# Block-recursive branch projections of a hybrid trunk layer: how weight sums, products and operand differences are made

## What was changed

Three parts, all in this stage. (1) A weight sum is now a transfer that adds the next weight block from memory to the block in on-chip memory (`accum_op=ALU.add`), issued by GpSimd; GpSimd's `tensor_tensor` additions and differences are gone. (2) The products of neighbouring column steps are interleaved by a list, `MIXED_ORDER`; keeps, combinations and gate products follow the list. (3) The branch outputs stay as plain f32 (`o_raw`, `ob_raw`) until their differences are made, each by one VectorE instruction; only then are the three plain blocks of a branch split. Eight gate loads are split in two groups, the last head's transposed probabilities use another pair of PSUM banks, and the order in which the output projection's first chunks are split and the merged rows are turned is changed.

```diff
-NG, YC = 4, 14
-MIXED = NG * YC
+NG = 4
+MIXED_ORDER = [(0, 0), (1, 0), (0, 1), (0, 5), (0, 2), (0, 3), (0, 4)]
+for n in range(1, NG):
+    MIXED_ORDER += [(n, 1), (n - 1, 6), (n, 2), (n, 5), (n, 3)] + ([(n + 1, 0)] if n + 1 < NG else []) + [(n, 4)]
+MIXED_ORDER += [(NG - 1, 6)]
+MIXED = 2 * len(MIXED_ORDER)
...
 def mixed_step(i):
-    n, r = divmod(i, YC)
-    return n, r // 2, r % 2
+    return (*MIXED_ORDER[i // 2], i % 2)
...
+        TOTAL_ADDS = [(0, 1), (1, 1), (0, 2), (0, 6), (1, 2), (1, 6), (2, 1), (2, 2), (2, 6), (3, 1), (3, 2), (3, 6)]
...
-            def sum_blocks(o, other, waits):
-                for semaphore, count in waits:
-                    pool.wait_ge(semaphore, count)
-                pool.tensor_tensor(o[:, :], o[:, :], other[:, :], ALU.add).then_inc(S("m_summed"), 1)
...
+            def add_total(n, p):
                 for c in range(2):
+                    chain = S(f"m_added{c}")
+                    earlier = total_added(n, p) - 16
+                    used, name = {1: (0, "12"), 2: (1, "22"), 6: (2, "21")}[p]
+                    pool.wait_ge(f_lo_ready, mixed_at(n, used) + c + 1)
+                    if earlier:
+                        pool.wait_ge(chain, earlier)
+                    dst = m_tot[n % 2][c][:, :].rearrange("p (k n) -> p k n", n=512)
+                    pool.dma_start(dst, mixed_block(n, name, c), accum_op=ALU.add).then_inc(chain, 16)
+
+            def add_low(n):
+                pool.wait_ge(S("m_low_in"), 32 * (n + 1))
                 for c in range(2):
+                    dst = m_low[c][:, :].rearrange("p (k n) -> p k n", n=512)
+                    pool.dma_start(dst, mixed_block(n, "22", c), accum_op=ALU.add).then_inc(S("m_low_added"), 16)
+
+            for n, p in TOTAL_ADDS:
+                add_total(n, p)
+                if (n, p) == (1, 1) or n and p == 2:
+                    add_low(n if p == 2 else 0)
...
-            def sw_out_high(j):
+            def sw_out(j):
                 act.wait_ge(S("sw_o_done"), j + 1)
-                act.activation(ob_hi[:, j], bank[5], ACT.Copy).then_inc(S("o_hi_ready"), 1)
+                act.activation(ob_raw[:, j], bank[5], ACT.Copy).then_inc(S("o_hi_ready"), 1)
...
-            def mixed_difference(o, one, other, signal):
-                (hi1, lo1), (hi2, lo2) = plain(one), plain(other)
-                link(dve.tensor_tensor(o[:, :, :], hi1, hi2, ALU.subtract))
-                link(dve.tensor_tensor(o[:, :, :], o[:, :, :], lo1, ALU.add))
-                dve.tensor_tensor(o[:, :, :], o[:, :, :], lo2, ALU.subtract).then_inc(S(signal), 1)
...
+            def mixed_difference(side, p):
+                r11, r12, r21, r22 = ((AR11, AR12, AR21, AR22), (BR11, BR12, BR21, BR22))[side]
+                raw = SUM_RAW[side]
+                one, other = ((r21, r22), (r11, raw[0]), (r12, raw[1]), (r11, r21))[p - 1]
...
+                dve.tensor_tensor(raw[p - 1], one, other, ALU.subtract).then_inc(S("m_raw"), 1)
...
+            def plain_low(side, x):
+                hi, lo = PLAIN_SPLIT[side][x]
...
+                dve.tensor_tensor(lo, PLAIN_RAW[side][x], hi.bitcast(F32), ALU.subtract).then_inc(S("o_split"), 1)
```

More of the change, by code:

```diff
@@ L220, in build_trunk @@
         o_lo = at("o_lo", 112 * KB, [P, HEADS, T], F32R)
+        o_raw = at("o_raw", 112 * KB, [P, HEADS, T], F32)
+        o_dead = at("o_dead", 96 * KB, [P, HEADS, T], F32)
         ob_hi = at("ob_hi", 64 * KB, [P, HEADS, T], F32R)
         ob_lo = at("ob_lo", 80 * KB, [P, HEADS, T], F32R)
+        ob_raw = at("ob_raw", 80 * KB, [P, HEADS, T], F32)
+        oa_sums = [at(f"oa_sums{x}", off * KB, [P, 4, 2 * P], F32) for x, off in enumerate((64, 68, 76, 72))]
         w_raw = at("w_raw", 128 * KB, [P, RING, CK * P], F32)
@@ L311, in build_trunk, with block, quarters @@
         pos_i = at("pos_i", SCR + 6 * KB, [P, T], I32)
-        def halves(hi, lo, t, k):
-            return hi[:, 4 * k:4 * k + 4, t * 2 * P:(t + 1) * 2 * P], lo[:, 4 * k:4 * k + 4, t * 2 * P:(t + 1) * 2 * P]
+        def block(o, t, k):
+            return o[:, 4 * k:4 * k + 4, t * 2 * P:(t + 1) * 2 * P]
+        def quarters(o):
+            return [block(o, t, k) for t in range(2) for k in range(2)]
         def mixed_sum(name, hi, lo):
             return (at(name + "_hi", hi, [P, 4, 2 * P], F32R)[:, :, :], at(name + "_lo", lo, [P, 4, 2 * P], F32R)[:, :, :])
-        OA11, OA12, OA21, OA22 = [halves(o_hi, o_lo, t, k) for t in range(2) for k in range(2)]
@@ L320, in build_trunk @@
-        OB11, OB12, OB21, OB22 = [halves(ob_hi, ob_lo, t, k) for t in range(2) for k in range(2)]
+        AH11, AH12, AH21, AH22 = quarters(o_hi)
+        AL11, AL12, AL21, AL22 = quarters(o_lo)
+        AR11, AR12, AR21, AR22 = quarters(o_raw)
+        BH11, BH12, BH21, BH22 = quarters(ob_hi)
+        BL11, BL12, BL21, BL22 = quarters(ob_lo)
+        BR11, BR12, BR21, BR22 = quarters(ob_raw)
         MS1, MSQ = mixed_sum("ms1", 32 * KB, 36 * KB), mixed_sum("msq", 40 * KB, 44 * KB)
         MS4, MS3 = mixed_sum("ms4", SCR + 4 * KB, SCR), mixed_sum("ms3", SCR + 8 * KB, SCR + 12 * KB)
-        MIXED_STAT = ((OA11, MS1, MSQ, MS4, MS3, OA12, OA22), (OB11, OA21, OA11, OA12, OA22, OB12, OB22))
@@ L324, in build_trunk @@
[L324 to L330, removed]
+        SUM_RAW = ([s[:, :, :] for s in oa_sums], (AR21, quarters(o_dead)[2], AR12, AR22))
@@ new lines, in build_trunk @@
+        SUM_SPLIT = ((MS1, MSQ, MS4, MS3), ((AL11, AL21), (AH11, AH21), (AH12, AL12), (AH22, AL22)))
+        PLAIN_RAW = ((AR11, AR22, AR12), (BR11, BR22, BR12))
+        PLAIN_SPLIT = (((AH11, AH21), (AH22, AL22), (AH12, AL12)), ((BH11, BH21), (BH22, BL22), (BH12, BL12)))
+        MIXED_STAT = [(PLAIN_SPLIT[x][0], *SUM_SPLIT[x], PLAIN_SPLIT[x][2], PLAIN_SPLIT[x][1]) for x in range(2)]
+        m_tot = [[at(f"m_tot{x}{c}", off + 4 * KB * c, [P, 2 * 512], F32) for c in range(2)] for x, off in enumerate((128 * KB, 48 * KB))]
@@ L331, in build_trunk @@
+        m_low = [at(f"m_low{c}", (136 + 4 * c) * KB, [P, 2 * 512], F32) for c in range(2)]
+        m_b22 = [at(f"m_b22{c}", SCR + (16 + 4 * c) * KB, [P, 2 * 512], F32) for c in range(2)]
         m_b21 = [at(f"m_b21{c}", (56 + 4 * c) * KB, [P, 2 * 512], F32) for c in range(2)]
@@ L598, in mixed_at @@
         def mixed_at(n, p):
-            return FRONT + YC * n + 2 * p
+            return FRONT + 2 * MIXED_ORDER.index((n, p))
         def mixed_block(n, name, c):
@@ L607, in mixed_source, with total_added, mixed_kept, mixed_made @@
             n, p, c = mixed_step(i)
-            return m_b22[c] if p in (3, 4) else m_b21[c] if p == 5 else m_tot[n % 2][c]
+            return {3: m_b22, 4: m_low, 5: m_b21}.get(p, m_tot[n % 2])[c]
+        TOTAL_ADDS = [(0, 1), (1, 1), (0, 2), (0, 6), (1, 2), (1, 6), (2, 1), (2, 2), (2, 6), (3, 1), (3, 2), (3, 6)]
+        def total_added(n, p):
+            return 16 * (TOTAL_ADDS.index((n, p)) + 1)
+        def mixed_kept(n, name):
+            return 3 * (NF + n) + ("11", "22", "12").index(name) + 1
+        def mixed_made(n, name):
+            return 3 * (NF + n) + ("11", "12", "22").index(name) + 1
+        def mixed_gated(n, name):
+            return 4 * n + ("11", "12", "22", "21").index(name) + 1
+        O_B = 3
+        PLAINS = 6
+        HIGHS = O_B + HEADS + 3
         def mixed_pair(n):
@@ L821, in gate_block @@
                 return gate_dram[n // 2][t0:t0 + 2, :, c0:c0 + 512].rearrange("t p d -> p t d")
[L823 to L826, removed]
+            G_ORDER = ("11", "12", "22", "21")
+            for c in range(2):
+                sp.wait_ge(w_lo_ready, C_XQ - RING + c + 1)
+                mixed_load(0, "11", c)
+            sp.wait_ge(chunk_done, C_XQ - 1)
+            for c in range(2):
+                mixed_load(1, "11", c)
+            for c in range(2):
+                sp.wait_ge(w_lo_ready, C_XQ - RING + 2 + c + 1)
+                mixed_load(0, "12", c)
             sp.wait_ge(chunk_done, C_XQ)
-            for name in ("22", "21"):
-                for c in range(2):
-                    mixed_load(0, name, c)
+            for c in range(2):
+                mixed_load(0, "21", c)
             for name in ("11", "12", "21", "22"):
                 sp.wait_ge(S(STORES[name]), front_stored(NF - 1))
-            for n in range(2):
-                for name in V_ORDER:
-                    sp.dma_start(mixed_rows(n, name), gate_block(n, name)).then_inc(S("gate_in"), 16)
+            for name in G_ORDER:
+                sp.dma_start(mixed_rows(0, name), gate_block(0, name)).then_inc(S("gate_b_in0"), 16)
             sp.wait_ge(S("sw_o_done"), HEADS)
             for c in range(2):
-                mixed_load(1, "11", c)
+                mixed_load(0, "22", c)
+            for name in G_ORDER:
+                sp.dma_start(mixed_rows(1, name), gate_block(1, name)).then_inc(S("gate_b_in1"), 16)
             def gate_b_load(x):
@@ L845, in gate_b_load, with mixed_reload @@
                     sp.wait_ge(S("m_gated"), 8 + x - 1)
```

(184 more changed lines are left out.)

213 lines of the change are left out of this document (85 added, 128 removed).

## The computation

```python
def reference(x, ...):                       # x: (1, 512, 2048) f32
    h = rmsnorm(x, norm_mix[l])
    q_a, f_a, i_a, g_a, q_b, k_b, v_b, gate_a, gate_b = jnp.split(h @ w_in[l], IN_OFFSETS, axis=-1)
    o_a = hgrn2_mixer(q_a, f_a, i_a, g_a, ...)     # (1, 512, 1024)
    o_b = swa_mixer(q_b, k_b, v_b, ...)            # (1, 512, 1024)
    y_a = o_a @ w_proj_a[l]                        # w_proj_a, w_proj_b: (1024, 2048)
    y_b = o_b @ w_proj_b[l]
    merged = jax.nn.sigmoid(gate_a) * y_a + jax.nn.sigmoid(gate_b) * y_b
    x = x + merged @ w_out[l]
    ...                                            # cross-attention, SwiGLU, final norm
```

## Where the time went without the edit

| | |
|---|---|
| median of 3 runs | 2767.75 us |
| profiled execution | 2767.32 us, span 2765.4 us |
| TensorE busy | 2670.8 us (97%) |
| VectorE busy | 1884.8 us (68%) |
| ScalarE busy | 1370.6 us (50%) |
| GpSimd busy | 623.1 us (23%) |
| stage 953 to 1176 us: TensorE, VectorE, ScalarE, GpSimd busy | 182.85, 198.66, 86.50, 123.28 us |

### One profiled run, no edit

How to read it: one execution, slowest core, us unless ns; L and a number is a source line. 1 busy time by engine, 2 the same in 40 slices (tenths; PEclk the granted TensorE clock), 3 DMA queues, 4 the chain that set the end, 5 groups by cost and what they waited for, 6 DMA issues and landing times.

```text
span 2765.4 us, 33259 instructions
## 1 busy us (share of the span) xinstructions
PE 2670.8 (97%) x12726; PEld 2206.5 (80%) x12726; DVE 1884.8 (68%) x2128; ACT 1370.6 (50%) x1692; POOL 623.1 (23%) x400
## 2 busy tenths in 40 slices
PE   8999999999999887979999999999999999999998
PEld 7888888788887765767877888888888888888887
DVE  5855555677746789868737666655556667678787
ACT  6544444555545543444546544444444445544446
POOL 7121111000022357412043111111222111221311
PEclk9999999999999989999999999999999999999999
DMA  8788778323232422377428787778787787888985
GB/s 278 197 204 199 193 190 185 103 84 87 80 91 62 138 77 84 115 179 185 130 98 206 178 197 171 172 175 177 172 176 167 176 197 207 205 200 222 205 213 135
DMA packets 314976, 450.01 MB, mean 163 GB/s; under 512 B 30328, under 2 KB 139216, under 8 KB 312272
## 3 DMA queue, kind: packets, MB, share of 16 engines
q1 hardware_dynamic: 231936, 288.33, 32.7%
q0 software_dynamic: 79968, 154.16, 32.4%
q10 hardware_dynamic: 2928, 5.56, 0.6%
HBM read 413.65 MB, written 34.34 MB: 162 GB/s over the span
## 4 chain that ended last, share of the span: by engine, by line
PE 73%; issue 11%; DVE 6%; POOL 5%; DMA 3%; ACT 2%; SPq 0%; POOLq 0%; ACTq 0%; DVEq 0%
PE psum L1182 13%; PE psum L1184 13%; PE psum L1183 13%; PE psum L1604 8%; PE psum L1606 8%; PE psum L1605 8%; PE psum L1315 2%; PE psum L1316 2%; PE psum L1317 2%; DMA f_raw<-in_w_down 2%; DVE m_lo L3177 1%; POOL w_lo L1028 1%; POOL f_raw L1155 1%; PE psum L1365 1%; PE psum L1857 1%
## 5 line engine op out<-in xcount | busy, mean ns | idle before, releaser
L3507 DVE TENSOR_TENSOR f_lo<-f_raw,f_hi 128x1024 fp32r<-128x1024 f32 x458 | 559.3, 1224 | 398.8 <-ACT f_hi L2547 397.8
L2547 ACT ACTIVATE f_hi<-f_raw 128x1024 fp32r<-128x1024 f32 x460 | 486.7, 1060 | 621.5 <-PE psum L1606 310.2
L1136 POOL DMA_DIRECT2D f_raw<-in_w_up x132 | 159.0, 1205 | 662.3 <-DVE f_lo L3507 653.8
L2868 DVE TENSOR_TENSOR fr_lo<-fr_raw,fr_hi 128x1024 fp32r<-128x1024 f32 x140 | 171.3, 1225 | 159.2 <-ACT fr_hi L2021 159.2
L1028 POOL TENSOR_TENSOR w_lo<-w_raw,w_hi 128x1024 fp32r<-128x1024 f32 x55 | 136.1, 2490 | 547.4 <-ACT w_hi L1947 546.8
L2021 ACT ACTIVATE fr_hi<-fr_raw 128x1024 fp32r<-128x1024 f32 x140 | 148.3, 1061 | 200.0 <-PE psum L1317 100.6
L1182 PE MATMUL psum<-op_hi,w_lo 128*128 128x512 f32 x576 | 235.9, 410 | 8.2 <-POOL w_lo L1028 8.2
L1183 PE MATMUL psum<-op_lo,w_hi 128*128 128x512 f32 x576 | 226.7, 394 | 0.0
L1184 PE MATMUL psum<-op_hi,w_hi 128*128 128x512 f32 x576 | 226.6, 393 | 0.0
L1155 POOL DMA_DIRECT2D f_raw<-in_w_down x70 | 85.9, 1432 | 286.2 <-DVE f_lo L3507 283.6
L1040 POOL DMA_DIRECT2D fr_raw<-in_w_in x60 | 72.4, 1207 | 312.8 <-DVE fr_lo L2868 302.1
(11 more groups left out here) (520 smaller groups left out, 6844.1 us busy)
## 6 DMA issues: line engine op xcount, KB each, us to landing
f_raw<-in_w_up POOLq DMA_DIRECT2D x132, 512.0 KB, 6.4
f_raw<-in_w_gate SPq DMA_DIRECT2D x88, 512.0 KB, 3.9
f_raw<-in_w_down POOLq DMA_DIRECT2D x70, 512.0 KB, 8.9
f_raw<-in_w_down SPq DMA_DIRECT2D x66, 512.0 KB, 5.1
w_raw<-in_w_in SPq DMA_DIRECT2D x64, 512.0 KB, 4.1
fr_raw<-in_w_in SPq DMA_DIRECT2D x60, 512.0 KB, 4.4
fr_raw<-in_w_in POOLq DMA_DIRECT2D x60, 512.0 KB, 7.5
f_raw<-in_w_up SPq DMA_DIRECT2D x44, 512.0 KB, 4.7
```

Of the source, the lines that this page charges most:

```text
L1136: pool.dma_start(raw_pieces(x, slot), up_block(n, p, c), accum_op=ALU.add).then_inc(raw_added[c], 16)
L2547: act.activation(f_split(i)[0][:, :], split_source(i)[:, :], ACT.Copy).then_inc(f_hi_ready, 1)
L2868: dve.tensor_tensor(fr_lo[front_slot(i)][:, :], front_source(i)[:, :], fr_hi[front_slot(i)][:, :].bitcast(F32), ALU.subtract).then_inc(f_l ...
L3507: dve.tensor_tensor(lo[:, :], split_source(i)[:, :], hi[:, :].bitcast(F32), ALU.subtract).then_inc(f_lo_ready, 1)
```

## On the chip

Change in run time: -2.5%.

The kernel after takes 2697.16 us (median of 4 runs, 2695.85 to 2702.42) against 2767.91 us before: a ratio of 0.9745, 95% interval 0.9729 to 0.9762, 70.75 us less. The profiled execution of after is the slowest of the four, 2702.42 us with a span of 2700.6 us, so the two traces show 64.8 us of the difference.

The account below looks back on a forecast made before the run. TensorE should bound the stage, but VectorE's late splits held it up. With 152 + 12 + 18 us the stage would take 182 us in place of 223, 41 us less, discounted to 38: 2730 us, range 2715 to 2747.

Parts of the forecast that it names:

- Step 1: Projection stage before: TensorE should be the limit but idles 40.2 of 223 us, waiting for low halves of splits from VectorE.
- Step 2: VectorE in the stage: without GpSimd's additions splits return to 1224 ns, saving 46.8 us and more; it then needs roughly 145 us.
- Step 3: Projection stage: VectorE no longer sets the pace; another product, 5.4 us of large matmuls, lies between most products and their sums.
- Step 4: Weight sums in the stage: each now costs a transfer of about 6.4 us instead of 2.9 us.
- Step 5: Stage total: 152 us large matmuls, 12 us small ones, some 18 us idle: 182 us in place of 223, about 41 less.
- discount: Stage gain of 41 us lowered to 38 us, as new waits are likely where the order of three engines changes.
- The risk named: Summing transfers on one in-order queue land 2 to 3 us late for most of 24 total sums; about 2775 us; slower: 0.04.

## Afterwards

### Why the prediction was right in its direction and wrong in its size

- **The main cause.** TensorE stopped waiting for split weights. In the projection stage its idle time fell from 39.0 to 8.6 us (of which 30.8 and 4.9 us ended with a split), and its busy time by 14.0 us at a mean granted clock of 0.97 in place of 0.92; at the start of the output projection its waits for splits fell from 14.9 to 0.7 us. Of the parts of the change that were undone alone, the interleaved order of products weighs most: with the order of before put back the kernel took 2734.4 us against 2697.2 us, 37 us more, as TensorE then stood before sums that had not yet landed. The new start of the output projection is worth 20 us: undone alone, 2717.1 us. VectorE's relief is needed for the full gain: with 41 us of VectorE work put back into the stage the kernel took 2718.2 us, 21 us more, though the stage was still 27 us shorter than before. These parts overlap and do not add up to shares. The sums by transfer and the differences in one instruction were not undone alone, so their own worth is not shown.

- **Step 1, TensorE is idle because VectorE's splits come late: right in the main.** In the stage before, 30.8 us of TensorE's 39.0 us of idle time ended with a split and 7.9 us with the last softmax. But VectorE was not the only reason why splits were late: ScalarE, which makes the high half first, waited 42.1 us for weight sums and 25.9 us for operand differences, against 23.5 and 1.3 us after.

- **Step 2, the splits return to 1.224 us once GpSimd no longer adds: right.** They took 1.223 us after, against 1.751 and 2.501 us. VectorE's work fell from 195 to 131 us in the stage; 145 us had been forecast. When the additions of before were cut to 16 of 1024 columns, the splits fell to 1.41 and 1.45 us with nothing else changed, so most of the slowing came from these additions. Two groups of VectorE in the stage before tell which instructions suffer (busy us, mean ns; idle):

```profile
L3209 DVE TENSOR_TENSOR rows_m<-rows_m,mc 128x1024 f32<-128x1024 f32 x6 | 10.7, 1779 | 0.2
...
L3209 DVE TENSOR_TENSOR rows_m<-rows_m,psum 128x1024 f32<-128x1024 f32 x2 | 2.4, 1208 | 0.0
```

  The gate product of two operands in on-chip memory (SBUF) took 1779 ns, the same product with its second operand in PSUM 1208 ns. The Trainium skill, GPSIMD Engine Reference, section 1 (Specifications), says that GpSimd shares its SBUF interface with VectorE and that they contend when a VectorE instruction has two inputs there; the trace agrees, 1779 against 1208 ns. One by one it is plainer: of the six products with both operands in SBUF, the three beside a working GpSimd took 2.18 to 2.41 us and the three beside an idle one 1.22 to 1.23 us, while the two with an operand in PSUM took 1.21 us beside a working GpSimd.

- **Step 3, without the additions VectorE no longer sets the pace, and the interleaving covers the slower transfers: right, but the cover was given no price.** With VectorE just as relieved (129.6 us of work) but the products in the old order, the stage took 203.4 us in place of 175.1: ScalarE waited 56.8 us for sums to land. The reason is a chain of dependence: split a block, add the next one to the total, split the total, multiply. In the old order the next product needs that total at once. This is the order's worth beside transfers that land after 8 to 10 us. What it would be worth with quick sums is not shown: with the additions of before cut to 16 columns the stage took 194.0 us in the old order, but there TensorE's longest wait for a split, 5.4 us, followed a wait of ScalarE for an operand difference.

- **Step 4, a summing transfer costs about 6.4 us: mis-sized, without harm.** It landed after 9.3 to 10.1 us, with the DMA engines busy for 0.95 of the stage. In the old order such a delay shows, as five waits of TensorE of 25.5 us in all behind late sums; in the new order one wait for a split, of 4.9 us, is left in the stage.

- **Step 5, the sum: the terms that missed.** The stage was forecast to shrink by 41 us and shrank by 44.3 us: 8.6 us of idle time were left instead of 18, while TensorE was busy for 166.5 us instead of 164. The 3 us taken off as a discount were not needed. What the prediction had at nothing, without a reason, is all that lies outside this stage: the sum ended where the output projection begins. There ScalarE had been standing 8 us before a copy of turned rows while the next weight split waited behind it in its queue; the changed order took that stretch from 43.4 to 27.5 us, 15.9 us in the traces and 20 us by the medians when it was undone alone. The stage also started 4.8 us earlier, 2.7 us of it because TensorE's wait for the first split was shorter (2.3 in place of 5.0 us). So 38 + 3 + 3.3 + 15.9 + 4.8 = 65.0 us, where the two spans differ by 64.8 us. The medians differ by 6 us more, as the profiled execution was the slowest of its kernel; in the run that undid only the start of the output projection the stage took 170.9 us in place of 175.1, without the wait of 4.9 us, so that wait may belong to this one execution.

- **The risk named.** Late sums were to eat the gain, with a time of about 2775 us. In the old order they eat a part of it: the stage took 203.4 us with transfers, against 219.4 us in the kernel before, and the kernel 2734.4 us. In the new order they hardly do, since nearly always another product lies between a split and the product of its sum: 175.1 us.

What stays open is how the 24 us that the old kernel gained from cutting its additions divide between slower splits and the additions' own 2.9 us: a substitute load on GpSimd raised the splits only to 1.53 us and cost 6 to 8 us.

### What to carry to other kernels

When a chain of split, sum and split feeds the matrix engine, put independent products between its links: here, with sums that land after some 10 us, the order alone was worth 37 us. Then read every stretch in which the change moves a queue, also behind the stage that it names; a copy that waits for the matrix engine, in front of a split that the matrix engine waits for, cost 20 us. A substitute load must not share a queue with the signals under study, or it measures their delay.

### What the runs showed of the hardware

Small GpSimd instructions are dear: a subtraction of 128x256, both of whose inputs are one broadcast block of 128x128, took 1114 ns (972 ns in the kernel before with its additions cut), so four take 3.9 to 4.5 us where one addition of 128x1024 took 2.9 us. Such a load slowed VectorE's splits only to between 1.37 and 1.54 us, where the large additions had raised them to 2.5 us; why is not shown. Summing transfers of 512 KB landed after 9.3 to 10.1 us with the DMA engines busy for 0.95 of the time, against 6.4 us in the feed-forward part. In the old order of products they took 8.0 to 9.8 us at a share of 0.82; what sets the time is not shown.
